# First layer of an encoder: last output slab, residual and turning by token tile, and the norm's factor moved behind gate and up

**Profiler page.** The page is one execution under the profiler, slowest core; times in us unless marked ns, Lnnn a source line. Parts: engine busy times, 40 slices in busy tenths (PEclk is TensorE's granted clock), DMA queues, the critical chain, the costliest instruction groups (busy, mean ns, idle before and its releaser), DMA issues.

```text
span 1537.1 us, 17857 instructions
## 1 busy us (share of the span) xinstructions
PE 1409.2 (92%) x6827; PEld 1138.3 (74%) x6827; DVE 1180.6 (77%) x1026; ACT 986.4 (64%) x971; POOL 44.7 (3%) x53
## 2 busy tenths in 40 slices
PE   5997999999798879999999999999999999999984
PEld 5956788888695668777877777877777877777773
DVE  5475455555648588888888998898898898888885
ACT  5364443334536457877777777776777787778773
POOL 1031000000002010000000000000000000000000
PEclk9999999999899989999999999999999999999998
DMA  8604455554450545999999999999999999999991
GB/s 279 208 19 151 144 185 191 191 191 164 139 178 27 205 147 210 375 382 378 373 368 351 369 378 376 378 362 382 357 362 379 376 356 378 361 367 383 381 370 44
DMA packets 184041, 430.98 MB, mean 280 GB/s; under 512 B 6781, under 2 KB 9893, under 8 KB 183957
## 3 DMA queue, kind: packets, MB, share of 16 engines
q1 hardware_dynamic: 182996, 426.82, 76.0%
q0 software_dynamic: 960, 3.05, 0.7%
HBM read 428.53 MB, written 1.05 MB: 279 GB/s over the span
## 4 chain that ended last, share of the span: by engine, by line
PE 60%; DVE 24%; issue 8%; ACT 7%; DMA 1%; SPq 0%; DVEq 0%; ACTq 0%
PE bank L1540 17%; PE bank L1542 16%; PE bank L1541 16%; DVE w_lo L954 15%; ACT w_hi L575 5%; PE bank L1860 2%; PE bank L1861 2%; PE bank L1634 1%; PE bank L1906 1%; PE bank L1599 1%; PE bank L1840 1%; DVE arena L1426 1%; DVE at_hi L1419 1%; PE bank L1831 1%; DVE arena L1401 1%
## 5 line engine op out<-in xcount | busy, mean ns | idle before, releaser
L954 DVE TENSOR_TENSOR w_lo<-raw,w_hi 128x2048 fp32r<-128x2048 f32 (+1 forms) x401 | 902.7, 2277 | 198.0 <-ACT w_hi L575 162.7
L575 ACT ACTIVATE w_hi<-raw 128x2048 fp32r<-128x2048 f32 (+1 forms) x366 | 693.1, 1907 | 196.8 <-PE bank L1542 150.6
L1540 PE MATMUL bank<-w_hi,act_hi 128*128 128x512 f32 (+1 forms) x800 | 310.2, 388 | 3.3 <-DVE w_lo L954 1.7
L1542 PE MATMUL bank<-w_hi,act_lo 128*128 128x512 f32 (+1 forms) x800 | 307.1, 384 | 0.0
L1541 PE MATMUL bank<-w_lo,act_hi 128*128 128x512 f32 (+1 forms) x800 | 307.1, 384 | 0.0
L1860 PE MATMUL bank<-w_hi,act_hi 128*128 128x512 f32 x448 | 182.5, 407 | 22.7 <-DVE w_lo L954 21.6
L1540 PEld LDWEIGHTS bank<-w_hi,act_hi 128*128 128x128 f32 x800 | 151.0, 189 | 34.3 <-DVE w_lo L954 2.2
L1861 PE MATMUL bank<-w_lo,act_hi 128*128 128x512 f32 x448 | 175.5, 392 | 0.0
L1542 PEld LDWEIGHTS bank<-w_hi,act_lo 128*128 128x128 f32 x800 | 150.9, 189 | 30.3
L1541 PEld LDWEIGHTS bank<-w_lo,act_hi 128*128 128x128 f32 x800 | 151.1, 189 | 28.8
L1540 PE MATMUL bank<-w_hi,at_hi 128*128 128x512 f32 x336 | 134.1, 399 | 9.0 <-DVE w_lo L954 7.6
(11 more groups left out here) (218 smaller groups left out, 1425.6 us busy)
## 6 DMA issues: line engine op xcount, KB each, us to landing
raw<-in_moe_w_gate_dram SPq DMA_DIRECT2D x111, 1024.0 KB, 6.8
raw<-in_moe_w_up_dram SPq DMA_DIRECT2D x110, 1024.0 KB, 7.6
raw<-in_moe_w_down_dram SPq DMA_DIRECT2D x110, 1024.0 KB, 6.3
raw<-in_ffn_w_gate_dram SPq DMA_DIRECT2D x14, 1024.0 KB, 5.1
raw<-in_ffn_w_up_dram SPq DMA_DIRECT2D x14, 1024.0 KB, 5.1
raw<-in_ffn_w_down_dram SPq DMA_DIRECT2D x14, 1024.0 KB, 4.8
raw<-in_b_w_in_dram SPq DMA_DIRECT2D x10, 1024.0 KB, 5.1
raw<-in_a_w_out_dram SPq DMA_DIRECT2D x4, 1024.0 KB, 5.9
```

What stands on the lines that cost most here:

```text
L575: nc.scalar.activation(w_hi[:, ring, :, 0:width], src[:, :, 0:width], ACT.Copy).then_inc(cut_hi, 1)
L954: nc.vector.tensor_tensor(w_lo[:, ring, :, 0:width], raw_at(c, turns)[0][:, :, 0:width], w_hi[:, ring, :, 0:width].bitcast(F32), ALU.subtr ...
L1540: nc.tensor.matmul(o, l_hi, r_hi, start=start, stop=False)
L1542: return nc.tensor.matmul(o, l_lo, r_hi, start=False, stop=stop)
```

**Old kernel.**

| what | value |
|---|---|
| time, median of 3 runs | 1543.22 us (1542.6 to 1544.2) |
| profiled execution: its own time | 1539.07 us |
| profiled execution: its span | 1537.1 us |
| PE busy | 1409.2 us (92%) |
| DVE busy | 1180.6 us (77%) |
| ACT busy | 986.4 us (64%) |
| mean granted TensorE clock | 0.978 |

**Task.**

```python
def rmsnorm(x, g):
    y = x * lax.rsqrt(jnp.mean(x * x, axis=-1, keepdims=True) + EPS)
    return y * g
def swiglu(h, wg, wu, wd):
    return (jax.nn.silu(h @ wg) * (h @ wu)) @ wd
...
    o = jnp.concatenate([mix, mem_out], axis=-1) @ w_out      # 256x1024 @ 1024x1024
    x = x + rmsnorm(o, g[1])
    h = rmsnorm(x, g[2])
    if i % 2 == 0:
        f = swiglu(h, ffn_w_gate[j], ffn_w_up[j], ffn_w_down[j])   # 1024 -> 3584 -> 1024
    else:
        f = moe_swiglu(h, moe_w_router[j], moe_w_gate[j], moe_w_up[j], moe_w_down[j])
    x = x + rmsnorm(f, g[3])
```

**Patch.** Slab 6 runs both of its halves for token tile 0 and then both for tile 1. Each tile has its own sum of squares, root, inverse and residual. The residual's result `x_sb` is transposed as it is, tile by tile (tile 0 into banks 6 and 7, tile 1 into banks 4 and 5), and cut in 128x128 blocks. The first gate product runs tile by tile in the order tile 0 half 0, transposes of tile 1, tile 0 half 1, tile 1. The factor 1/rms of the norm is no longer in the operand: it is computed later into `ffn_rstd` and applied as the scale of Silu on the gate and in the product with up, in every chunk of the dense layer.

```diff
@@ ScalarE
+            def tile_squares(s, t):
+                if t == 0:
+                    act.wait_ge(tile_out, 1)
+                else:
+                    act.wait_ge(w_used, 2 * s + 2)
+                nc.scalar.activation(junk[:, t, 512:1024], bank[first_bank(s) + t][:, :], ACT.Square,
+                                     accum_out=ss4[:, 1, t:t + 1]).then_inc(evac_act if t else tile_sq, 1)
+            def tile_his(t, blocks):
+                for c in blocks:
+                    if c % 4 == 0:
+                        act.wait_ge(tile_turned, 2 * t + c // 4 + 1)
+                    nc.scalar.activation(act_hi[:, c, t * P:(t + 1) * P], tile_bank(t, c), ACT.Copy,
+                                         scale=g_col[:, 8 * FFN_N + c:8 * FFN_N + c + 1]).then_inc(tile_hi, 1)
...
-                    last = nc.scalar.activation(sil[:, t, :], bank[t][:, :], ACT.Silu)
+                    last = nc.scalar.activation(sil[:, t, :], bank[t][:, :], ACT.Silu, scale=ffn_rstd[:, t:t + 1])
...
-            for i, s in enumerate(A_OUT):
-                cut_next(s)
-                out_squares(s, i)
-            root_of(0, TT)
-            norm(x_sb, (res_done, 1))
+            cut_next(A_OUT[0])
+            out_squares(A_OUT[0], 0)
+            cut(FFN_H)
+            tile_squares(A_OUT[1], 0)
+            root_of(0, 1)
+            cut(FFN_H + 1)
+            tile_squares(A_OUT[1], 1)
+            tile_his(0, range(4))
+            root_of(1, 2)
+            tile_his(0, range(4, KC))
+            tile_his(1, range(KC))
+            cut(FFN_H + 2)
+            for t in range(TT):
+                squares_of(x_sb, t)
+                root_of(t, t + 1)
             load_table(ACT.Silu)
-            turn_rows(2, FFN_N)
-            cut(FFN_H + 2)
+            act.wait_ge(ffn_scaled, 1)
             first_chunk(FFN_H, 0, TT)
@@ VectorE
+            def tile_sum(s, t):
...
+                chained(nc.vector.tensor_tensor(ss[:, t:t + 1], ss4[:, 0, t:t + 1], ss4[:, 1, t:t + 1], ALU.add))
+                mean_of(t, t + 1)
+            def tile_residual(s, t):
+                ins = nc.vector.tensor_tensor(tok[:, t, 512:1024], bank[first_bank(s) + t][:, :],
+                                              g_row[:, 0, 512:1024], ALU.mult)
...
+                inverse_of(t, t + 1)
+                residual(t)
+            def tile_los(t, f):
+                dve.wait_ge(tile_hi, 4 * (2 * t + f) + 4)
+                for c in range(4 * f, 4 * f + 4):
+                    last = nc.vector.scalar_tensor_tensor(
+                        out=act_lo[:, c, t * P:(t + 1) * P], in0=tile_bank(t, c),
+                        scalar=g_col[:, 8 * FFN_N + c:8 * FFN_N + c + 1],
+                        in1=act_hi[:, c, t * P:(t + 1) * P].bitcast(F32), op0=ALU.mult, op1=ALU.subtract)
+                last.then_inc(tile_done, 1)
...
-                    last = nc.vector.tensor_tensor(hid[:, t, :], bank[2 + t][:, :], sil[:, t, :], ALU.mult)
+                    last = nc.vector.scalar_tensor_tensor(out=hid[:, t, :], in0=bank[2 + t][:, :],
+                                                          scalar=ffn_rstd[:, t:t + 1], in1=sil[:, t, :],
+                                                          op0=ALU.mult, op1=ALU.mult)
...
-            for i, s in enumerate(A_OUT):
-                cut_next(s)
-                out_gains(s, i, 0)
-            dve.wait_ge(out_sq, 2)
-            add_out()
-            norm_rows(x_sb)
-            turn_rows(2, FFN_N)
+            cut_next(A_OUT[0])
+            out_gains(A_OUT[0], 0, 0)
+            cut(FFN_H)
+            tile_sum(A_OUT[1], 0)
+            tile_residual(A_OUT[1], 0)
+            cut(FFN_H + 1)
+            tile_sum(A_OUT[1], 1)
+            tile_los(0, 0)
+            tile_residual(A_OUT[1], 1)
+            tile_los(0, 1)
+            tile_los(1, 0)
+            tile_los(1, 1)
             cut(FFN_H + 2)
+            for t in range(TT):
...
+                last = nc.vector.reciprocal(ffn_rstd[:, t:t + 1], root[:, t:t + 1])
+            last.then_inc(ffn_scaled, 1)
+            dve.wait_ge(ffn_scaled, 1)
@@ TensorE
+            def project_tiles(s):
+                for t in range(TT):
+                    for i in range(2):
...
+                        if t == 0:
+                            pe.wait_ge(cut_lo, h + 1)
+                        for a in range(4):
+                            k = 4 * i + a
+                            last = three(bank[first_bank(s) + t][:, :], act_hi[:, k, t * P:(t + 1) * P],
+                                         act_lo[:, k, t * P:(t + 1) * P], w_hi[:, ring, a, :], w_lo[:, ring, a, :],
+                                         k == 0, k == KC - 1)
+                        if t == 1:
+                            last.then_inc(w_used, 1)
+                    if t == 0:
+                        last.then_inc(tile_out, 1)
+            def turn_tile(t):
+                pe.wait_ge(res_done, t + 1)
+                for c in range(KC):
+                    last = nc.tensor.transpose(tile_bank(t, c), x_sb[:, t, c * P:(c + 1) * P], ident[:, :])
+                    if c % 4 == 3:
+                        last.then_inc(tile_turned, 1)
+            def first_gate():
+                for t in range(TT):
+                    for i in range(2):
+                        pe.wait_ge(tile_done, 2 * t + i + 1)
+                        if t == 0:
+                            pe.wait_ge(cut_lo, FFN_H + i + 1)
...
+                        if t == 1:
+                            last.then_inc(w_used, 1)
+                        elif i == 0:
+                            turn_tile(1)
...
-            project(A_OUT[1])
-            turn_rows(2)
-            gate_or_up(FFN_H, FFN_H, 0, TT, 2)
+            project_tiles(A_OUT[1])
+            turn_tile(0)
+            first_gate()
             gate_or_up(FFN_H + 2, FFN_H + 2, 2, TT)
```

More of the change, by code:

```diff
@@ L232, in build_encoder @@
         rstd = small[:, 6:8]
+        ffn_rstd = small[:, 8:10]
         mx, neg, den, e_sink, inv, tot, inv_l = (per_group[:, i, :, :] for i in range(7))
@@ L278, in build_encoder @@
         out_sq = sem("out_sq")
+        tile_out, tile_sq, tile_turned = sem("tile_out"), sem("tile_sq"), sem("tile_turned")
+        tile_hi, tile_done, ffn_scaled = sem("tile_hi"), sem("tile_done"), sem("ffn_scaled")
         lam_red, lam_exp = sem("lam_red"), sem("lam_exp")
@@ L307, in build_encoder, with turning @@
         MEM_N, A_N, FFN_N, B_N, MOE_N = range(5)
+        def turning(k):
+            return k - (k > FFN_N)
         row_gains = [norm_g[0, 1], norm_g[0, 3], norm_g[1, 1], norm_g[1, 2], norm_g[1, 3]]
@@ L372, in turn_bank, with tile_bank @@
             return bank[(0 if k == B_N else 4) + c // 2]
+        def tile_bank(t, c):
+            return bank[(6, 4)[t] + c // 4][:, (c % 4) * P:(c % 4 + 1) * P]
         def score_bank(g):
@@ L559, in _ @@
             pool.wait_ge(g_in[1], 32)
-            pool.wait_ge(normed, 5 * TT)
-            pool.wait_ge(turned, 20)
+            pool.wait_ge(normed, 4 * TT)
+            pool.wait_ge(turned, 16)
             for t in range(TT):
@@ L642, in turn_rows @@
                     if c % 2 == 0:
-                        act.wait_ge(turned, 4 * k + c // 2 + 1)
+                        act.wait_ge(turned, 4 * turning(k) + c // 2 + 1)
                     last = nc.scalar.activation(act_hi[:, c, :], turn_bank(k, c)[:, (c % 2) * T:(c % 2 + 1) * T],
@@ L1000, in turn_rows @@
                 for c in blocks:
-                    dve.wait_ge(act_hi_done, 8 * k + c - c % 2 + 2)
+                    dve.wait_ge(act_hi_done, 8 * turning(k) + c - c % 2 + 2)
                     last = nc.vector.scalar_tensor_tensor(
@@ L1037, in add_out @@
                     residual(t)
+            def tile_sum(s, t):
+                if t == 0:
+                    dve.wait_ge(out_sq, 1)
+                    dve.wait_ge(tile_sq, 1)
+                else:
+                    dve.wait_ge(evac_act, TURNS[s] + 1)
+                chained(nc.vector.tensor_tensor(ss[:, t:t + 1], ss4[:, 0, t:t + 1], ss4[:, 1, t:t + 1], ALU.add))
[3 more added lines that the diff above has]
+                                              g_row[:, 0, 512:1024], ALU.mult)
+                if t:
+                    ins.then_inc(evac_dve, 1)
+                    dve.wait_ge(evac_dve, TURNS[s] + 1)
+                else:
+                    chained(ins)
+                inverse_of(t, t + 1)
[8 more added lines that the diff above has]
+                last.then_inc(tile_done, 1)
             def add_y(r, src):
@@ L1253, in _ @@
             attention(0)
-            for i, s in enumerate(A_OUT):
-                cut_next(s)
-                out_gains(s, i, 0)
-            dve.wait_ge(out_sq, 2)
-            add_out()
-            norm_rows(x_sb)
-            turn_rows(2, FFN_N)
-            cut(FFN_H + 2)
+            cut_next(A_OUT[0])
[10 more added lines that the diff above has]
+            tile_los(1, 1)
+            cut(FFN_H + 2)
```

(34 more changed lines are left out.)

**Predicted.** TensorE was taken to set the pace except in the seam between slab 6 and the first gate product. The gate ending 8.8 us earlier, less 0.4 for unseen waits, gave 1534.8 us, range 1532.5 to 1538.5.

**Outcome.** Run time stayed within half a per cent, down by 0.34%.

| what | before | after |
|---|---|---|
| median (7 runs each) | 1542.60 us (1538.36 to 1544.2) | 1536.82 us (1532.04 to 1541.29) |
| ratio, 95% interval | 1 | 0.9966 (0.9952 to 0.9979) |
| profiled execution, its span | 1539.07, 1537.1 us | 1541.29, 1539.3 us |
| PE busy | 1409.2 us | 1416.1 us |
| mean granted clock | 0.978 | 0.975 |

The account below looks back on a forecast made before the run.

Parts of the forecast that it names:

- The gap is one serial chain over both tiles: Between slab 6 and first gate product: 11.4 us without a product, filled by residual, norm, turning and cut of both tiles.
- The gate begins at about 148.5: After slab 6, counted from 144.9: 8 transposes 0.9 us, four blocks to high parts 1.3, four to low parts 1.3.
- Its first twelve matmuls cover tile 1's residual: Start of the first gate product: twelve matmuls (2.7 us) cover tile 1's residual, which VectorE ends near 150.6.
- The gap is shorter than the 6.39 us after which the clock was seen low, so little clock loss: Ahead of the gate: a remaining gap of 2.7 us, too short for much loss of TensorE's clock.
- 8.8 had been forecast: End of the first gate product: near 160.3 instead of 169.1, 8.8 us earlier.
- What follows is only moved forward: Everything behind the gate merely starts earlier; later squares, table load and scaled product lie beside matmuls; 0.4 us off for unseen waits.

**Why the prediction held, and which of its steps failed.**

Forecast were 1534.8 us in a range of 1532.5 to 1538.5, and 8.4 us saved. Measured were 1536.8 and 5.2 saved by the ratio: the direction and the range held, the size of the saving was too large by 3.

The main cause of the measured gain is that the serial chain between the attention's output projection and the dense layer's first product, 11.4 us without a product on TensorE, was cut to 3.0 by taking the second norm out of it and by letting each token tile's chain run behind the other tile's matmuls. In four traces of the changed kernel the stretch from the end of the first attention to the first transposes of the dense layer's hidden rows (the product of gate and up) took 58.3 to 59.9 us, in three of the kernel before 65.8 to 67.4: 7.7 less in the mean. Where the attention ahead happened to run alike, the whole span was shorter by 6.4 us in one pair of traces and by 3.1 in another. Its parts, each by a run:

- With the first gate product put back to wait for both tiles, and all else as in the changed kernel, the time was 1542.1 us against 1541.6 before, ratio 1.0000 (0.9986 to 1.0013), and the gate began 5.2 us later. The tilewise gate, which covers tile 1's residual, turning and cut, is the largest part.
- With slab 6, the last slab of the output projection, alone put back to its old order the gate began 1.2 us later (one trace).
- With only the norm's factor moved the kernel took 1539.5 us against 1541.6, ratio 0.9996 (0.9982 to 1.0010), and the gate began 8.1 us behind the last output matmul instead of 11.4. So dropping the second norm from the path is worth 3.3 of the 8.4 us by which the gate comes sooner, the smaller part; its share of the time is too small for these runs, whose interval reaches from 2.8 us faster to 1.5 slower.

The steps one by one:

- "The gap is one serial chain over both tiles": right. In the order of the chain it was the residual of both tiles (2.48 us), the norm, 16 transposes and the two cuts.
- "The gate begins at about 148.5", 3.6 us behind slab 6: measured 3.0. Four high parts took 1.14 us and four low parts 1.13, a little under the 1.3 each that were estimated. Between slab 6's end and the high parts lie tile 1's squares on ScalarE (0.6 us), which run beside the last transposes. What the forecast had not seen is a second chain just as long: VectorE cuts a weight half until 1.6 us behind slab 6's end, because the half's slot is freed later when slab 6 runs by tile, and could begin the low parts only 0.1 us after the high parts were there.
- "Its first twelve matmuls cover tile 1's residual": right. The residual ended 2.1 us into the gate, and tile 1 was turned without a wait.
- "The gap is shorter than the 6.39 us after which the clock was seen low, so little clock loss": wrong half the time. The 6.39 us were the whole wait. The windows of the trace before show the clock low well within it, less than 5 us behind the last output matmul (144.87; the granted clock is the third number from the right):

```profile
145.00:149.60 4.60, 0.00 (x0) 0.00 (x0) 4.09 (x7) 2.44 (x6) 0.00 (x0) 1.00 0.70 227
149.70:151.20 1.50, 0.00 (x0) 0.00 (x0) 1.18 (x4) 1.28 (x5) 0.58 (x1) 0.50 0.00 0
```

  In two traces of four of the changed kernel the granted clock fell to 0.5 as the gate began, behind an idle gap of 2.10 us, and eight matmuls followed each other every 0.43 us instead of every 0.227: 1.6 us more in the stretch. In the other two, with the same gap, it stayed at 1.00, and so it did with the gap filled by idle transposes, in a trace that had run like one of the falling ones up to there. The Trainium skill (TensorE: Matmul & The Clock Gate, "Part 1: The HAM clock gate") says that the activity watch runs freely, so that the same kernel shows different numbers of slow matmuls from run to run. These traces agree: eight in two, none in two. From the last output matmul to the end of the gate it was 24.2 us in the first trace before; with the fall it was 7.6 us less, without it 9.2, where 8.8 had been forecast.
- "What follows is only moved forward": this is the step that failed, and the main reason why the saving came out smaller. From the table load behind the dense layer to the end of the span the changed kernel took 1137.2 to 1138.1 us in four traces, the kernel before 1134.3 to 1135.3 in three: 3.1 more in the mean, on unchanged code. The loss is spread: 0.7 in the second layer's projections and attention, 0.9 between that attention's end and the next norm, 0.4 in the routing, 1.0 in the experts, 0.2 at the end. Where one piece can be seen alone it is the clock: the gather of 32 small matmuls at the experts' start took 4.88 us at a granted clock of 0.51 in the changed kernel and 3.81 at 1.00 before.

The sum closes: 7.7 saved ahead of the hidden rows' transposes less 3.1 behind the dense layer is 4.6, inside the timed 3.2 to 7.4. What else varies between executions is mainly the first attention, which the change doesn't touch and which ended anywhere from 123.3 to 134.1 us.

Open is whether the 3.1 us belong to the change or to how its work happens to stand against the clock. For the second speaks that the changed kernel with slab 6 in its old order, which keeps the moved factor, the scaled products and the tilewise gate, took 1134.2 us there and had no fall of the clock at the gather. For it speaks too how the loss goes with the clock. In the second layer the granted clock is at 0.5 around the last norm. It came back 5.3 to 5.6 us behind ScalarE's table load there in the six traces that have the fall at the gather (four of the changed kernel, one with the gap filled, one whose gate waits for both tiles), and 4.2 to 5.2 behind it in the five that don't, three of them of the kernel before. For the first speaks that four traces of four of the changed kernel have the loss and none of three before. Why the clock came back later in those four isn't shown: no run varied the start of the second layer alone. A cost of the scaled product in the dense layer behind its first chunk is ruled out: from the hidden rows' first transposes to the table load behind the dense layer both kernels took 211.9 us.

**What to carry to other kernels.**

Where two engines hand a whole activation back and forth between two products, split the chain by the row tile that the products already use, and put one tile's chain behind the other's matmuls on both sides: the consumer's order (5.2 us here) was worth more than the producer's (1.2, and nothing without the consumer's). A per-row factor that commutes with the product can be dropped from the chain; here that brought the product 3.3 us forward, too little to be told in the time of 1540. A few us saved in the middle of a long program are to be checked behind it as well: mark stages by events of the trace and compare several traces, best those in which the code ahead of the change ran alike, since one pair here would have shown the faster kernel as slower by 2.2 us.

**What the runs showed of the hardware.**

The same code ahead of the change, the first attention, ended at 123.3 to 134.1 us in eleven traces, with the granted clock over 80 to 120 us at 0.98 in the traces that ended first and at 0.67 in the one that ended last. That is a larger spread than the effect that was measured. TensorE need not be idle long for its clock to be found low when it resumes: behind gaps of 2.10 us it fell in two of four traces. And a low clock costs by the matmuls that run under it: in the first trace before it lasted 3.6 us into the gate and the stretch from the attention's end to the hidden rows' transposes took 67.4 us, in the third it was back before the gate began and the stretch took 65.8.
